# Finishing the last tokens of a routed-expert layer: eight tiles a turn in two halves instead of four

### What is the reference?

```python
for l in range(DEPTH):
    u = rms_norm(h, norm1_g[l])
    ...
    h = h + mix @ w_out[l]
    u2 = rms_norm(h, norm2_g[l])
    y = hierarchical_moe(u2.reshape(B * S, D), w_group_router[l], w_expert_router[l],
                         w_gate[l], w_up[l], w_down[l])
    h = h + y.reshape(B, S, D)
return rms_norm(h, final_g)
```

### Which lines change?

A turn of the tail now takes eight tiles. They lie in `gu_raw`, the buffer into which the experts' raw gate and up weights were loaded, cut into eight slices of 1024 values a partition. All eight index columns are loaded and all eight gathers issued before any arithmetic. The two halves of four have semaphores of their own for gathers landed, eps added and root taken: ACT begins the first half's squares when its four gathers have landed, and POOL takes the first half's root ahead of the first four stores and the second half's ahead of the last four. The number of turns is computed by a shift of 3 instead of 2; the plan holds the same number of tail tiles (40).

```diff
@@ constants
-TAIL_U = 4
+TAIL_SHIFT = 3
+TAIL_U = 1 << TAIL_SHIFT
@@ plan_blocks
-            step.step(v.tensor_scalar(tiles[:, NV:NV + 1], t4_i[:], 2, None, ALU.arith_shift_right))
+            step.step(v.tensor_scalar(tiles[:, NV:NV + 1], t4_i[:], TAIL_SHIFT, None, ALU.arith_shift_right))
@@ run_experts
-        t_in = sig("t_in", TAIL_U, 0, 16)
+        t_in = [sig(f"t_in{b}", TAIL_U // 2, 0, 16) for b in range(2)]
         t_squared, t_scaled = sig("t_squared", TAIL_U), sig("t_scaled", TAIL_U)
-        t_eps_added, t_rooted = sig("t_eps_added", 1), sig("t_rooted", 1)
+        t_eps_added, t_rooted = sig("t_eps_added", 2), sig("t_rooted", 2)
...
-        tail = [*xg, hb[0]]
+        HALF = TAIL_U // 2
+        per_buf = KD * 2 * F // D
+        tail = [gu_raw[:, b // per_buf, b % per_buf * (D // (2 * F)):(b % per_buf + 1) * (D // (2 * F))]
+                .rearrange("p k n -> p (k n)") for b in range(TAIL_U)]
@@ gpsimd
             for n in range(2):
+                pool.wait_ge(raw_in[n].sem, 48)
                 pool.wait_ge(y_taken[n].sem, n_iter * U + 1)
...
                     for b in range(TAIL_U):
-                        t_in.by(pool.indirect_dma_start(tail[b][:], None, h_rows, rows_of(tidx[b]),
+                        t_in[b // HALF].by(pool.indirect_dma_start(tail[b], None, h_rows, rows_of(tidx[b]),
                                                            bounds_check=T - 1, oob_is_err=False))
-                    root(tss[:], TAIL_U, t_squared, TAIL_U, t_eps_added, t_rooted, t, 0)
                     for b in range(TAIL_U):
+                        if b % HALF == 0:
+                            root(tss[:, b:b + HALF], HALF, t_squared, b + HALF, t_eps_added, t_rooted, t, b // HALF)
                         t_scaled.wait(pool, t, b + 1)
                         pool.sem_inc(begun, 1)
-                        t_stored.by(pool.indirect_dma_start(out, rows_of(tidx[b]), tail[b][:], None,
+                        t_stored.by(pool.indirect_dma_start(out, rows_of(tidx[b]), tail[b], None,
@@ scalar
-                        if b == 0:
-                            t_in.wait(a, t, TAIL_U)
+                        if b % HALF == 0:
+                            t_in[b // HALF].wait(a, t, HALF)
                         if b > 0:
                             t_squared.wait(a, t, b)
-                        t_squared.by(a.activation(junk[:], tail[b][:], ACT.Square, accum_out=tss[:, b:b + 1]))
+                        t_squared.by(a.activation(junk[:], tail[b], ACT.Square, accum_out=tss[:, b:b + 1]))
@@ vector
-                        normalize(tail[b][:], tss[:, b:b + 1], t_rooted, 1, t_scaled, t)
+                        normalize(tail[b], tss[:, b:b + 1], t_rooted, b // HALF + 1, t_scaled, t)
```

### What does the profiler show before the change?

The page is one execution under the profiler, slowest core; times in us unless marked ns, Lnnn a source line. Parts: engine busy times, 40 slices in busy tenths (PEclk is TensorE's granted clock), DMA queues, the critical chain, the costliest instruction groups (busy, mean ns, idle before and its releaser), DMA issues. The chain is left out here.

```text
span 2504.6 us, 48951 instructions
## 1 busy us (share of the span) xinstructions
PE 2161.2 (86%) x13933; PEld 1875.6 (75%) x13934; DVE 1506.6 (60%) x2670; ACT 1283.1 (51%) x2447; POOL 956.6 (38%) x824
## 2 busy tenths in 40 slices
PE   3999999999999983999999925999989899998880
PEld 3999898999898982888888814778777777776760
DVE  5666656677776565676776753565556545645551
ACT  5555555555555562555555503565546545645441
POOL 2000000000000001343343416888877877877763
PEclk9999999999999996999999966999999999999995
DMA  4111011111101016443444407787898898789862
GB/s 156 35 34 33 33 33 45 47 33 34 41 33 33 33 41 176 147 147 143 149 145 143 150 27 222 190 219 194 216 296 215 236 272 226 189 236 270 246 130 74
DMA packets 249925, 333.44 MB, mean 133 GB/s; under 512 B 76561, under 2 KB 193297, under 8 KB 249810
## 3 DMA queue, kind: packets, MB, share of 16 engines
q1 hardware_dynamic: 194354, 219.31, 26.5%
q0 software_dynamic: 55472, 113.21, 19.2%
HBM read 262.24 MB, written 147.21 MB: 163 GB/s over the span
## 5 line engine op out<-in xcount | busy, mean ns | idle before, releaser
L110 PE MATMUL proj<-u_hi,w_lo 128*128 128x256 f32 x1792 | 524.3, 293 | 57.3 <-ACTq L425 28.3
L111 PE MATMUL proj<-u_lo,w_hi 128*128 128x256 f32 x1792 | 507.2, 283 | 0.0
L112 PE MATMUL proj<-u_hi,w_hi 128*128 128x256 f32 x1792 | 507.1, 283 | 0.0
L110 PEld LDWEIGHTS proj<-u_hi,w_lo 128*128 128x128 f32 x1792 | 343.5, 192 | 77.8 <-issue 53.2
L825 POOL MEMSET unused<- 128x660 int32 x1 | 0.6, 648 | 946.9 <-POOLq L118 946.9
L111 PEld LDWEIGHTS proj<-u_lo,w_hi 128*128 128x128 f32 x1792 | 343.8, 192 | 1.2
L112 PEld LDWEIGHTS proj<-u_hi,w_hi 128*128 128x128 f32 x1792 | 343.6, 192 | 0.0
L110 PE MATMUL gu<-gu_hi,x_lo 128*128 (+1 forms) x680 | 279.5, 411 | 9.4 <-DVE gu_lo L1725 6.9
L112 PE MATMUL gu<-gu_hi,x_hi 128*128 (+1 forms) x680 | 270.9, 398 | 0.0
L111 PE MATMUL gu<-gu_lo,x_hi 128*128 (+1 forms) x680 | 270.2, 397 | 0.0
L1507 POOL DMA_INDIRECT h_rows<-ys,slot x87 | 186.6, 2145 | 41.2 <-issue 23.6
(11 more groups left out here) (333 smaller groups left out, 5129.0 us busy)
## 6 DMA issues: line engine op xcount, KB each, us to landing
gu_raw<-in_w_gate SPq DMA_DIRECT2D x32, 1024.0 KB
gu_raw<-in_w_up SPq DMA_DIRECT2D x32, 1024.0 KB
dn_raw<-in_w_down SPq DMA_DIRECT2D x32, 1024.0 KB
xt<-in_x SPq DMA_DIRECT2D x34, 512.0 KB, 4.6
mt<-mixT SPq DMA_DIRECT2D x34, 512.0 KB, 4.3
x_tile<-in_x SPq DMA_DIRECT2D x34, 512.0 KB, 5.0
h_rows<-h_tile SPq DMA_DIRECT2D x32, 512.0 KB, 4.3
u_rows<-u_tile SPq DMA_DIRECT2D x32, 512.0 KB, 2.6
```

The costliest lines, as they stand in the source:

```text
L110: pe.matmul(out, w_lo, x_hi, start=first, stop=False)
L111: pe.matmul(out, w_hi, x_lo, start=False, stop=False)
L112: return pe.matmul(out, w_hi, x_hi, start=False, stop=last)
```

### What were the times without the change?

| | |
|---|---|
| time, median of 3 | 2506.51 us (2505.06 to 2508.39) |
| profiled execution | 2506.32 us |
| its span | 2504.6 us |
| busy: PE, DVE, ACT, POOL | 86%, 60%, 51%, 38% of the span |

### What did the forecast say?

The tail's serial chain was taken as the bound: 54.5 us falls to 33.1, 21.4 us less, and four more index columns add 4.7 us, so net 16.7 us less: 2489.8 us, range 2486.0 to 2494.5.

### What happened to the run time?

The edit saved 0.83% of the run time.

The changed kernel takes 2484.85 us (median of 4 runs, 2480.49 to 2489.69) against 2505.78 us of the kernel before (4 runs, 2503.24 to 2508.39). The ratio is 0.9917, 95% interval 0.9895 to 0.9939, so it is faster by 20.9 us at the medians, with 15 to 26 us inside the interval. The profiled execution took 2486.06 us, its span is 2484.3 us.

The account below looks back on a forecast made before the run.

Parts of the forecast that it names:

- the span from the first gather to the end of the last store's issue: Tail: one turn's 23.5 us plus 9.6 us for the second half's root, scaling and stores, 33.1 against 54.5 us.
- a smaller miss: Tail: first-half gathers land later because eight share the queue, some 3 us; no chance of its own given.
- eight index columns to delay the first gather: Tail's head: POOL waits for eight columns instead of four, delaying the first gather by 4.7 us, up to 5.6.
- the part behind the last store's issue: End of the kernel, after the last store's issue: claimed to stay as it was, no change.
- everything ahead of the tail at no change: Stages before the tail, expert loop included: the change acts only behind the last expert block, so no gain or loss counted.
- strongest counter-case: Expert loop: other addresses and code add 0.2 us per block, 16.8 us, time stays about 2506.6; within 0.2% chance 0.03.

### Why the prediction got the mechanism right and the range wrong

The tail is what runs behind the last scatter of the expert loop: it finishes the tiles that are left.

- The main cause of the measured gain is that one turn of eight tiles in two overlapped halves replaces two serial turns of four. The kernel before ran 69.9 us from the last scatter to the end, the changed one 52.8 us in one trace and 50.9 in another: 17.1 to 19.0 us of some 21 us measured (2505.78 to 2484.85 us, ratio 0.9917, interval 0.9895 to 0.9939; in a second set of runs 2507.21 to 2486.17 us, ratio 0.9929, interval 0.9911 to 0.9947).
- The prediction took the span from the first gather to the end of the last store's issue to go from 54.5 to 33.1 us. It measured 33.0 us, and 34.1 in the second trace. This step was right, and experiments split it. With the second four gathers issued only behind the first four stores the span was 45.1 us and the kernel took 2498.91 us, so issuing them early is worth 12.0 us; the other 9.4 us are the dropped wait for the first turn's stores to land and the second load of index columns. With all eight squares awaited and all eight roots taken at once it was 39.6 us and the kernel took 2495.27 us, so without the halves 6.5 us of the gain are lost.
- The prediction named as a smaller miss that the first four gathers land some 3 us later because eight share the queue. From the first gather to the first square passed 9.0 and 10.1 us in two traces of the changed kernel against 9.1 us before, and 9.5 us with only four gathers issued ahead. So this miss was 1 us at most.
- The prediction took eight index columns to delay the first gather by 4.7 us, up to 5.6. The upper value is four times the 1.4 us a column that it read from SP's first turn. For the 4.7 it gave no working; SP's second turn, whose four columns took 3.85 us with 0.33 us for the last one, would give it: 1.17 us a column. The eight columns took 8.54 and 9.45 us to issue in two traces against 4.57 us for four, 4.0 and 4.9 us more, and in both the first gather came 3.3 to 3.4 us behind the last of them, as before. That the columns are the cause is shown by waiting for four of them first: the gather then came 11.6 us behind the last scatter instead of 16.4 us, with the other columns still loading.
- The whole delay was 5.4 us in the first trace and 2.4 us in the second, because SP's loads began 4.5 or 0.5 us behind the last scatter; the kernel before began them 3.1 us behind it. The prediction read that offset from one trace and took it as fixed.
- The prediction kept the part behind the last store's issue unchanged. It fell from 4.4 us to 3.4 us, and was 3.4 to 3.5 us in the four other traces that run the new tail. The tail's loop is written for 10 turns before and 5 after, of which 8 and 4 are passed without work after the last one that runs. With the number of turns forced to 0, where 10 and 5 are passed empty, the difference behind the last scatter was 2.1 us. An estimate from both is 0.25 to 0.4 us for an empty turn; that this is the cause was argued, not tried by itself.
- The step that failed is the one that put everything ahead of the tail at no change and let the range be 2486.0 to 2494.5 us. The tail gave 17.1 us less in the profiled pair, against 16.7 forecast; that it came so close is in part luck, as the way to the first gather grew by 0.7 us more than forecast and the part behind the last store 1.0 us less. But the expert loop, with the same instructions, took 920.0 us in the trace before and 916.9 us after, and 915.6 to 924.5 us in all eight traces of this study; single runs of the changed kernel lie between 2480.49 and 2492.74 us. The base moved too: the forecast started from 2506.51 us, and with a fourth run the kernel before has a median of 2505.78 us. A range of 3.8 us below the forecast had no room for these, and the measured median, 2484.85, fell 1.15 us outside it. A second set of six runs gave 2486.17 us, just inside, so on which side of the bound the median fell was chance.
- Whether the loop's 3.2 us belong to the change is not settled. With the number of tail turns forced to 0 in both kernels the changed one was still faster by 7.6 us at the medians (2455.86 and 2448.26 us), 5.5 of them ahead of the tail, which speaks for an effect, though the intervals of the two overlap. But three other kernels that share its buffers and its expert loop had loops of 918.8, 922.6 and 924.5 us, which speaks against one that comes with the buffers, and two traces of the kernel before, with and without its tail, had 920.0 and 923.6 us. What moves the loop by these us was not found.
- The forecast's strongest counter-case, that new addresses and code would lengthen each of the loop's 84 blocks by 0.2 us and eat the gain, did not occur: the loop became no longer.

### What carries over to other kernels?

A tail of dependent steps is priced by its serial chain, and taking the next group's loads ahead of the current group's stores was worth their issue, landing and first pass (12.0 us here), while one group of double size without halves gives back part of that (6.5 us). Look at what the first work of the merged group now waits for: loading eight columns instead of four took 4.0 to 4.9 us more ahead of the gain, and waiting for half of them took the delay away in the trace, though the median of that kernel (2485.65 us) shows no gain over 2484.85 and 2486.17 us. Where the change is worth less than 1% of the kernel, let the range hold the scatter of the untouched stages as well as that of the sum.

### What did the runs show of the hardware that was not expected?

- With one turn of eight and no halves, VectorE scaled eight tiles in a row (9.65 us). Of the indirect stores that POOL issued beside it, the first took 1.19 us and the next three 2.02 to 2.08 us; the four behind it took 0.97 to 0.98 us. With four scalings in a row (4.87 us) the first took 1.19 us and one was slow (2.02 and 2.04 us in the two halves). The scaling reads two inputs from SBUF, the tile and `fg`. By the Trainium skill, page "SBUF — State Buffer", section "Who interferes with whom", a VectorE instruction with two SBUF inputs contends with a GpSimd instruction that reads SBUF, and which of them is held up depends on the order of issue. The slow stores agree with it; why the first beside each group was not slow the traces do not show, and no run took the second input away.
- The root of a 128x8 tile took POOL 1.68 us and that of a 128x4 tile 1.05 us, so one root of eight is cheaper than two of four by 0.42 us; the overlap of the halves was worth 6.5 us.
- The same expert loop of 84 blocks took from 915.6 to 924.5 us over eight traces, about 1%, in kernels that differ only behind or beside it.
